# Four-pair turning of the late heads and new banks for the compressed branch in the first attention of a two-layer block kernel

## What was changed

In the first attention the late heads are turned two at a time in four pairs (hooks 1 to 4) instead of four at a time in two (hooks 1 and 2), and in bank 6 alone. The outputs of all three attentions no longer go round 6 and 7 but take bank 7 for even and 6 for odd j. The second half of the compressed scores and both turned compressed probabilities move to banks 0 to 3. The second half of the compressed branch starts at pair 6 instead of 4, and its turning moves from pair 6 to 8; a new set of hooks, `behind`, puts the turning of the compressed probabilities behind that of the pair instead of ahead of it. In the second attention the last four late heads are turned in two hooks instead of one. The takes of the output projection's weights (`splits`) move one or two pairs on.

```diff
--- before.py
+++ after.py
@@ -534,7 +534,7 @@
                             ins = e.transpose(b[0:64, 256 * u + 128 * t:256 * u + 128 * t + 128], v, ID)
                     ins.then_inc(up("full", ("th", name, j)))
 
-            def attention(name, pairs, k, jo, ready, hooks={}, closing=None):
+            def attention(name, pairs, k, jo, ready, hooks={}, closing=None, behind={}):
                 def scores(i):
                     (h, _), (h2, _) = pairs[i]
                     for label in ready(i):
@@ -575,7 +575,7 @@
                         j, b, pt = h // 2, 64 * (h % 2), PT[2 * (m % 2) + u]
                         one = pairs[m][0][0] == pairs[m][1][0]
                         if h % 2 == 0 and (u == 0 or not one):
-                            bank("o", name, j, by=[("xs", name, jo + j)], of=(6, 7))
+                            bank("o", name, j, by=[("xs", name, jo + j)], of=(7 - j % 2,))
                         o = ps("o", name, j)
                         e.wait_ge(*at("pt", name, m, u))
                         e.matmul(o[b:b + 64, 0:256], v[:, 0, :], pt[:, 0:256], start=not one or u == 0, stop=False, skip_group_check=True)
@@ -598,6 +598,8 @@
                         hooks[i]()
                     if 2 <= i < n + 2:
                         turn(i - 2)
+                    if i in behind:
+                        behind[i]()
                     if i >= 3:
                         values(i - 3)
 
@@ -943,7 +945,7 @@
                 project("q1", "mix0", lambda t: [("qsq", 1, t)], between=second_layer)
 
                 def compressed(hf):
-                    b = bank("cs", hf, by=[("cs", hf)], of=(4, 5))
+                    b = bank("cs", hf, by=[("cs", hf)], of=(0, 1, 2, 3) if hf else (4, 5))
                     e.wait_ge(*at("kb"))
                     e.wait_ge(*at("lo", ("qt", hf), 6))
                     for t in range(TT):
@@ -953,7 +955,7 @@
                     ins.then_inc(up("full", ("cs_full", hf)))
 
                 def turn_compressed(hf):
-                    b = bank("pct", hf, by=[("pct", hf)], of=(4, 5))
+                    b = bank("pct", hf, by=[("pct", hf)], of=(0, 1, 2, 3))
                     e.wait_ge(*at("pc", hf))
                     for t in range(TT):
                         ins = e.transpose(b[0:120, tok(t)], CS[:, t, 8 * hf:8 * hf + 8, :].rearrange("p h n -> p (h n)"), ID)
@@ -973,11 +975,12 @@
                     return k + ([("lo", ("qt", i // 8), i % 8)] if i % 2 == 0 else [])
 
                 def late_heads(*js):
-                    turn_heads(("qt", 1), QN[:, :, 512:1024], js, [("qn", 1)], (6, 7))
+                    turn_heads(("qt", 1), QN[:, :, 512:1024], js, [("qn", 1)], (6,))
 
                 attention("nsa", nsa_pairs, keys, 0, ready,
-                          {0: lambda: compressed(0), 1: lambda: late_heads(0, 1, 2, 3), 2: lambda: late_heads(4, 5, 6, 7),
-                           3: lambda: turn_compressed(0), 4: lambda: compressed(1), 6: lambda: turn_compressed(1)}, closing)
+                          {0: lambda: compressed(0), 1: lambda: late_heads(0, 1), 2: lambda: late_heads(2, 3), 3: lambda: late_heads(4, 5),
+                           4: lambda: late_heads(6, 7), 6: lambda: compressed(1)}, closing,
+                          {3: lambda: turn_compressed(0), 8: lambda: turn_compressed(1)})
 
             def moba(stage):
                 def turned(t):
@@ -995,10 +998,11 @@
                 def ready(i):
                     return ([("lo", "skt", 0), ("lo", "skt", 2)] if i == 0 else []) + [("lo", ("bt", i // 4), 2 * i % 8)]
 
-                def late_heads(*js):
-                    turn_heads(("bt", 1), QN[:, :, 512:1024], js, [("bn", 1)], (6, 7))
-
-                attention("moba", moba_pairs, keys, 0, ready, {1: lambda: late_heads(0, 1, 2, 3), 2: lambda: late_heads(4, 5, 6, 7)})
+                def late_heads(*js, of=(6,)):
+                    turn_heads(("bt", 1), QN[:, :, 512:1024], js, [("bn", 1)], of)
+
+                attention("moba", moba_pairs, keys, 0, ready,
+                          {1: lambda: late_heads(0, 1, 2, 3, of=(6, 7)), 2: lambda: late_heads(4, 5), 3: lambda: late_heads(6, 7)})
 
             def mixer(stage):
                 def project_z(c):
@@ -1413,10 +1417,11 @@
                     high(("qt", 1), js, lambda j: q_of(8 + j), S[:, 8:9])
 
                 def weigh_and_late():
-                    late_heads(0, 1, 2, 3)
+                    late_heads(0, 1)
                     weigh(0)
 
-                attention("nsa", nsa_pairs, 0, {1: weigh_and_late, 2: lambda: late_heads(4, 5, 6, 7), 4: lambda: weigh(1)}, (6, 10))
+                attention("nsa", nsa_pairs, 0, {1: weigh_and_late, 2: lambda: late_heads(2, 3), 3: lambda: late_heads(4, 5), 4: lambda: late_heads(6, 7),
+                                                6: lambda: weigh(1)}, (8, 11))
 
             def moba(stage):
                 def query_rows(t):
@@ -1459,7 +1464,7 @@
                 def late_heads(*js):
                     high(("bt", 1), js, lambda j: q_of(8 + j), S[:, 8:9])
 
-                attention("moba", moba_pairs, 0, {1: lambda: late_heads(0, 1, 2, 3), 2: lambda: late_heads(4, 5, 6, 7)}, (3, 5))
+                attention("moba", moba_pairs, 0, {1: lambda: late_heads(0, 1, 2, 3), 2: lambda: late_heads(4, 5), 3: lambda: late_heads(6, 7)}, (4, 6))
 
             def mixer(stage):
                 shifted("mix2", stage, MT[:, 24:32], MT[:, 16:24], [("mod", 3), ("mod", 4)])
@@ -2133,14 +2138,18 @@
                     compressed(0)
 
                 def third_hook():
-                    late_heads(4, 5, 6, 7)
+                    late_heads(2, 3)
                     normalise(0)
+
+                def fourth_hook():
+                    late_heads(4, 5)
+                    turn_compressed(0)
 
                 compressed_keys()
                 q_part(1)
                 attention("nsa", nsa_pairs, 0, True,
-                          {0: first_hook, 1: lambda: late_heads(0, 1, 2, 3), 2: third_hook, 3: lambda: turn_compressed(0),
-                           4: lambda: compressed(1), 5: lambda: normalise(1), 6: lambda: turn_compressed(1)}, (6, 10))
+                          {0: first_hook, 1: lambda: late_heads(0, 1), 2: third_hook, 3: fourth_hook, 4: lambda: late_heads(6, 7),
+                           6: lambda: compressed(1), 7: lambda: normalise(1), 8: lambda: turn_compressed(1)}, (8, 11))
 
             def moba():
                 low_rows("kv", 0, col("kv", 0, 8))
@@ -2174,7 +2183,8 @@
                     low(("bt", 1), js, lambda j: q_of(8 + j), lambda j: q_of(8 + j), S[:, 8:9])
 
                 attention("moba", moba_pairs, 0, False,
-                          {0: lambda: q_norm("bn", "broot", 1), 1: lambda: late_heads(0, 1, 2, 3), 2: lambda: late_heads(4, 5, 6, 7)}, (3, 5))
+                          {0: lambda: q_norm("bn", "broot", 1), 1: lambda: late_heads(0, 1, 2, 3), 2: lambda: late_heads(4, 5),
+                           3: lambda: late_heads(6, 7)}, (4, 6))
 
             def mixer():
                 shifted("mix2")
```

## The computation

```python
def nsa_attention(xn, ...):          # first layer
    q, kc, vc, ks, vs, kw, vw, gl = split(xn @ w_in)
    q = rms_norm(to_heads(q)) * HEAD_DIM ** -0.5
    kc, vc = rms_norm(compress_blocks(kc)), compress_blocks(vc)   # 15 compressed keys
    p_c = masked_softmax(q @ kc.T - slopes * dist_c)              # compressed branch
    o_c = p_c @ vc
    o_s = masked_softmax(q @ ks.T - slopes * dist) @ vs           # selected branch
    o_w = masked_softmax(q @ kw.T - slopes * dist) @ vw           # window branch
    return (g[0] * o_c + g[1] * o_s + g[2] * o_w) @ w_out
def moba_attention(xn, kb, vb, ...): # second layer
    return (softmax(q @ kb.T - slopes * dist) @ vb) @ w_out
```

## The kernel as it stood

| | us |
|---|---|
| time, median of 3 runs | 1333.12 (1331.34 to 1333.24) |
| the profiled execution's own time | 1329.8 |
| its span in the trace | 1327.6 |
| PE busy | 1233.9 (93%) |
| DVE busy | 964.0 (73%) |
| ACT busy | 773.9 (58%) |
| chain that ended last: PE, DVE, ACT | 70%, 13%, 10% |

### Its profile

How to read it: one execution, slowest core, us unless ns; L and a number is a source line. 1 busy time by engine, 2 the same in 40 slices (tenths; PEclk the granted TensorE clock), 3 DMA queues, 4 the chain that set the end, 5 groups by cost and what they waited for, 6 DMA issues and landing times.

```text
span 1327.6 us, 15588 instructions
## 1 busy us (share of the span) xinstructions
PE 1233.9 (93%) x5843; PEld 1007.2 (76%) x5843; DVE 964.0 (73%) x1337; ACT 773.9 (58%) x1153; POOL 22.8 (2%) x38
## 2 busy tenths in 40 slices
PE   7997999999999898999999978999998988999997
PEld 5885777888887676788788756777777876788886
DVE  4976747898987787579989875767777865665444
ACT  6565746677777678457777656343345565544443
POOL 0000000000000000000000000000000001000000
PEclk9997999999999999999999988999998999999999
DMA  7750113698995521439999943667785633277520
GB/s 307 272 215 0 64 64 135 258 376 341 358 364 203 222 68 64 155 123 370 372 347 355 344 156 112 255 265 282 307 316 225 250 119 135 78 293 303 188 98 32
DMA packets 41178, 291.84 MB, mean 220 GB/s; under 512 B 4704, under 2 KB 5088, under 8 KB 6288
## 3 DMA queue, kind: packets, MB, share of 16 engines
q1 hardware_dynamic: 40176, 287.82, 56.9%
q0 software_dynamic: 784, 2.63, 0.6%
q10 hardware_dynamic: 144, 0.39, 0.1%
HBM read 289.78 MB, written 1.05 MB: 219 GB/s over the span
## 4 chain that ended last, share of the span: by engine, by line
PE 70%; DVE 13%; ACT 10%; issue 4%; DMA 2%; POOL 1%; POOLq 0%; ACTq 0%; DVEq 0%
PE ps L420 20%; PE ps L422 19%; PE ps L421 19%; DVE wl L1537 4%; ACT wh L1099 4%; DVE AR L1757 2%; DMA ring<-stream_dram 1%; ACT XN L1113 1%; PE ps L581 1%; ACT AR L1201 1%; PE ps L909 1%; DVE S L1693 1%; PE ps L534 1%; PE ps L448 1%; PE ps L649 1%
## 5 line engine op out<-in xcount | busy, mean ns | idle before, releaser
L1537 DVE TENSOR_TENSOR wl<-ring,wh 128x2048 fp32r<-128x2048 f32 x229 | 527.2, 2304 | 173.9 <-ACT wh L1099 170.2
L1099 ACT ACTIVATE wh<-ring 128x2048 fp32r<-128x2048 f32 x232 | 443.9, 1915 | 170.8 <-PE ps L422 125.6
L420 PE MATMUL ps<-wh,XH 128*128 128x512 f32 x1040 | 419.5, 403 | 14.4 <-DVE XH L1577 7.3
L422 PE MATMUL ps<-wh,XL 128*128 128x512 f32 x1040 | 410.7, 395 | 0.0
L421 PE MATMUL ps<-wl,XH 128*128 128x512 f32 x1040 | 409.9, 394 | 0.0
L420 PEld LDWEIGHTS ps<-wh,XH 128*128 128x128 f32 x1040 | 198.0, 190 | 59.6 <-issue 9.9
L422 PEld LDWEIGHTS ps<-wh,XL 128*128 128x128 f32 x1040 | 198.0, 190 | 43.5
L421 PEld LDWEIGHTS ps<-wl,XH 128*128 128x128 f32 x1040 | 198.7, 191 | 38.2
L420 PE MATMUL ps<-wh,HT 128*128 128x512 f32 x360 | 144.1, 400 | 7.2 <-DVE HT L1881 4.1
L422 PE MATMUL ps<-wh,HT 128*128 128x512 f32 x360 | 140.8, 391 | 0.0
L421 PE MATMUL ps<-wl,HT 128*128 128x512 f32 x360 | 140.7, 391 | 0.0
(11 more groups left out here) (298 smaller groups left out, 1267.5 us busy)
## 6 DMA issues: line engine op xcount, KB each, us to landing
ring<-stream_dram SPq DMA_DIRECT2D x272, 1024.0 KB, 5.9
H<-x_dram SPq DMA_DIRECT2D x2, 512.0 KB, 5.3
out_dram<-XN SPq DMA_DIRECT2D x2, 512.0 KB, 2.6
XN<-ag_dram POOLq DMA_DIRECT2D x1, 768.0 KB, 4.5
AR<-pT_dram POOLq DMA_DIRECT2D x2, 256.0 KB, 2.7
AR<-g_final_dram POOLq DMA_DIRECT2D x1, 512.0 KB, 4.0
C<-cols_dram ACTq DMA_DIRECT2D x1, 385.0 KB, 5.0
ring<-stream_dram SPq DMA_DIRECT2D x2, 144.0 KB, 5.2
```

The source lines that it names most:

```text
L420: e.matmul(o, ah, bh, start=start, stop=False)
L422: return e.matmul(o, al, bh, start=False, stop=stop)
L1099: e.activation(wh[:, k % WBUF, :], ring[:, n % RING, :], ACT.Copy, scale=1.0).then_inc(up("whi", ("whi", k)))
L1537: e.tensor_tensor(wl[:, k % WBUF, :], ring[:, n % RING, :], h.bitcast(F32), ALU.subtract).then_inc(up("wlo", ("wlo", k)))
```

## Expected

The prediction took PE to bound the first attention once the hooks are through, and to be on the path in them: about 6 us of waits plus 3 of clock, less 1 of new waits, gives 8 us and 1325 us (1321 to 1330.5).

## On the chip

New time over old: 0.9907, so faster.

| | before | after |
|---|---|---|
| time, median of 4 runs, us | 1333.18 (1331.34 to 1333.9) | 1320.69 (1319.53 to 1321.0) |
| ratio after to before | | 0.9907, 95% interval 0.989 to 0.9924 |
| the profiled execution's own time, us | 1329.8 | 1321.0 |
| its span, us | 1327.6 | 1318.8 |

The change makes the kernel faster by 12.5 us; the interval of the ratio, times 1333.18, is 10.1 to 14.7 us. The page of the kernel after: span, busy time by engine, granted clock per 40th of the span, and the chain that ended last.

A forecast was written before the change was run, and what follows sets the result against it.

The forecast's parts named there:

- PE's waits for the copy of the turned compressed probabilities (3.9 us) and for the read of the second compressed scores (0.7) go, and most of that for the normalised probabilities (1.9): First attention's hooks, 102 to 142 us: PE loses the 3.9 and 0.7 us waits and most of the 1.9, about 6 us.
- The 3.8 us that PE waits for the low parts of the first late heads stay: First attention's hooks: the second pair of late heads still needs the first's low part for the one bank; 3.8 us stays.
- New waits of about 1 us: First attention: new guests of banks 0 to 3 make scores of pairs 4, 7 and 9 wait, perhaps 1 us in all.
- the feared way to a slower kernel: Single late-head bank and shorter scores' lead: PE waits twice more, about 3.8 us each, ending at 1335 us; slower given 0.07.
- The lower clock costs 5 us, and 3 of them come back: First attention's hooks: 5 us go with the granted clock after PE's waits; fewer gaps give back some 3 us.
- The change to the second attention is worth nothing: Second attention: its part of the change was put at zero.
- All of the gain reaches the end: End of the kernel: PE is on the path in the hooks and DMA nearly idle, so 8 us should reach the end.

## Review

### Why the prediction was right in kind and too small

Forecast were 1325 us (1321 to 1330.5) and a gain of 8 us: about 6 us of PE's waits less, 3 us of its clock given back, 1 us of new waits. Measured were 1320.69 us and 12.5 us, of which the trace places 10.5 us between the first and the last scores of the first attention (74.9 and 64.4 us).

The main cause is the banks. Before, the turned compressed probabilities and the second compressed scores shared banks 4 and 5 with the turned probabilities of the pairs, so PE, whose work stands in a fixed order, stopped in the middle of a pair's turning until DVE had read the guest, as the compressed branch's data in these banks are called here. With the two lines that move them to the scores' banks put into the kernel before, and nothing else, the attention took 67.1 us instead of 74.9, half of the 7.8 us by shorter waits and half by a higher clock, and the ratio of the kernel's time to that before was 0.9943 (0.9917 to 0.997). With the whole change but these lines it took 73.3 us, and the ratio was 1.0009 (0.9979 to 1.0039). The late heads by twos bring 1.8 us by the traces, nearly all of it clock: with them by fours again the attention took 66.2 us instead of 64.4, PE was busy for 60.5 us instead of 58.9, and its waits were the same within 0.2 us. The lengths are of one execution each; those of the banks and of the whole change are borne out by the times. The later second half of the compressed branch and the new order were not tried alone.

- PE's waits for the copy of the turned compressed probabilities (3.9 us) and for the read of the second compressed scores (0.7) go, and most of that for the normalised probabilities (1.9): right. They are 0, 0 and 0.3 us; with the late heads by fours the last was 1.4.
- The 3.8 us that PE waits for the low parts of the first late heads stay: right, 3.8 us again.
- New waits of about 1 us, because the guests of banks 0 to 3 make the scores of pairs 4, 7 and 9 wait for the pair just before: right in size by luck, 1.2 us, and wrong in place. Those scores don't wait at all. 1.0 us is PE waiting twice more for bank 6 of the late heads (0.3 and 0.7; the feared way to a slower kernel had 3.8 for each), and 0.2 is the scores of pair 2 waiting for the exponentials of pair 0, before any guest is there. In all PE's waits between 100 and 150 us fell from 10.6 to 5.6 us, by 5.0; forecast was 6 less 1.
- The lower clock costs 5 us, and 3 of them come back: the step that failed, a term of the sum that was too small. PE's busy time from first to last scores fell from 64.4 to 58.9 us, by 5.5, at granted clocks of 0.89 and 0.97 and with the same work. Two errors lie in the term. The loss was taken as the excess over 0.163 us per product, the mean of the later pairs, less the waits; but the hooks bring many short products (those of the compressed scores have 30 columns), so full-speed work was put too high and the loss too low. The kernel before has three spells, stretches of about half the clock: their busy times (5.37, 5.45 and 3.70 us, at 0.52, 0.50 and 0.54) give a loss of 2.6 + 2.7 + 1.7 = 7.0 us. And the saving was scaled with the gaps, though only the spell behind the 3.8 us wait came back: after it the granted clock is 0.64 for 4 us, and PE runs at 1.00 from 112 us on.
- The clock is a cause here and not only a sign. In the kernel before, with idle products fitted into PE's waits so that the clock stayed at 1.00 and the waits in force, the attention took 71.4 us, 3.5 less. That is less than 7.0 because a spell costs only where PE sets the pace. The first, behind the 3.8 us wait, ends in a wait for DVE in both kernels, and with it filled PE turned the compressed probabilities no earlier (17.6 us after the first scores in both); the other two, an estimated 2.7 + 1.7 = 4.4 us, lie on the chain of work. So of the 5.5 us about 1 us, by which the first spell shrank, is no gain of its own; PE would have waited there instead. The times don't show the clock's share alone (ratio 0.9975, 0.9948 to 1.0002).
- The change to the second attention is worth nothing: the trace agrees (11.7 us ahead where the second attention begins, 10.9 where the third ends); this part was not tried alone.
- All of the gain reaches the end: that of the attention does, but the end is not so sharp. The stretch from the last scores of the first attention to the end of the span differs between the profiled runs, 1156.8 us before, 1158.5 after, and 1154.6 to 1162.1 in the experiments, though hardly anything in it was changed; so the two profiled spans differ by 8.8 us only. Over 31 runs on one chip the kernel before took 1323.15 to 1336.82 us, and its time went with its mean granted clock: 1323 us at 0.978 in four of them, 1336 to 1337 us at 0.967 to 0.971 in three. So the 2 us between the trace's 10.5 and the 12.5 of the medians are left unplaced; the same kernel differs by more from run to run. With the clock term at its 5.5 us the sum would have been 10.5 us and the time 1322.6 us.

The Trainium skill, "TensorE: Matmul & The Clock Gate", Part 1: TensorE's array has two rates, 1.2 GHz when it has been idle and 2.4 GHz when it has been busy. The trace agrees: the granted clock is 0.50 in the kernel before from 116 to 121.5 us, the second spell, and 1.00 from 142 to 172 us, where PE is busy all the time.

The Trainium skill, "Perfetto Trace Analysis", Matmul Optimizations, advises to use all eight accumulator banks. All eight were in use before; the run that changed only the banks shows that it also matters who shares one: 7.8 us.

### What to carry to other kernels

Look at who else goes round the banks of a tight loop: a guest that a slow, busy engine must read before the next step of the loop puts that engine's whole queue into the loop, and moving it to a ring with slack can cost two lines. Price a wait together with the clock that it costs: cut windows to the spells of low clock, take busy time times one minus the granted clock, and count a spell only where the chain of work runs through the matrix engine. Here that estimate was 4.4 us, and filling the waits brought 3.5. Price work by kind, not by the mean of another stretch's products.

### What the runs showed of the hardware

A wait of about 2 us brought the clock down in some places and not in others. In the kernel before, the spell at 0.50 from 116 us on stands behind two waits of 1.9 and 1.8 us. With the first three waits filled by idle products it still fell to 0.61 in 124.4 to 128.7 us, although PE had been busy for all of the 3.5 us before 121.5 us and 2.11 of the 2.90 us after that, mostly with products of 30 columns, and had waited only 0.8 us; with idle products fitted to the waits, and 6 and 5 of 256 columns more in that place, it stayed at 1.00. It stayed there too through a wait of 1.7 us that was left with these products ahead of the first compressed probabilities, and in the kernel before through the wait of 2.1 us that ends at 136.8 us. What decides between these isn't shown.
